# Seven half-block products for the first feed-forward product, mixed with the second over four hidden tiles

## The chip, the cores and the metric

The kernel runs on one core of one Trainium2 chip. The metric is the device time of one execution in microseconds (us); less is better.

## What is computed

Two transformer blocks over 512 tokens with 1024 channels, all in float32. The part that the change rewrites is the feed-forward layer at the end of the first block:

```
h = rmsnorm(x, norm_mlp_w[l]) * (1.0 + sc2) + sh2
ff = jnp.square(jax.nn.relu(h @ mlp_w1[l])) @ mlp_w2[l]
x = x + g2 * ff
```

`mlp_w1` is 1024 x 4096 and `mlp_w2` 4096 x 1024. The gate `g2` is one of six vectors from `silu(c) @ ada_w + ada_b`. The second block, which follows, begins with a projection of the new `x` to the gate path's values (here called the V units), and divides by the row norm only afterwards.

## The kernel before

Everything is kept channels first: `xT`, `h_hi` and `h_lo` are [128 channels, 8 channel tiles, 512 tokens]. A float32 product is made of three products of a reduced type: each operand is split into a high part (rounded to fp32r) and a low part (the rest), and `three` (L419) issues high x high, high x low and low x high. A 128 x 1024 piece of weights is a unit. A unit takes this way: SP loads it into one of the four buffers of `raw`, ACT copies it to `w_hi` (`hi_unit`, L381 to 393), DVE subtracts to get `w_lo` (`lo_unit`, L395 to 405), and PE uses it in 24 matmuls of 128 x 512. `w_hi` and `w_lo` have four places as well, and units are made three ahead of PE (LEAD).

The feed-forward layer is 64 units, in two halves. In each half sixteen units of `mlp_w1` make sixteen hidden tiles: PE sums over the eight channel tiles into a PSUM bank, ACT applies the relu (L1609), DVE squares (L2322), ACT squares again rounded for `hid_hi` (L1612), DVE subtracts for `hid_lo` (L2332). Then sixteen units of `mlp_w2` multiply the sixteen hidden tiles into eight rows of output; DVE adds each row to `xT` with the gate (L2254). The first three units are taken together, channel tile by channel tile, since the rows of `h` are only just being made (`first_units`). During the first half DVE also sums the eight tiles of the second gate (L2328, 1024 wide, from two buffers `ada2` that SP fills), and after its first rows PE adds that sum over the partitions (L595, sixteen matmuls of one column).

In the last half each new row of `xT` is squared twice by ACT (L1562, L1567) and copied times a scale as `h_hi` of the next stage (L1569); DVE adds the two squares to their sums (L2260, L2264) and makes `h_lo` (L2268). PE needs all eight squares after the first V unit, for the statistics (L1084).

Every engine runs its program strictly in the order written; the waits are on counting semaphores. SP's loads are such a program too: loops of four `raw` loads and, in the first half, two gate tiles after every four.

Of the kernel before, what the change touches and what calls it, by code (L numbers as in the profile page):

```python
# [5 lines left out]
P = 128  # L6
ALU = mybir.AluOpType
# [81 lines left out]
U_V = U_FF + 64  # L89
# [9 lines left out]
X_OUT, X_FF, X_FIN, X_AO, X_BO = 8, 16, 32, 40, 56  # L99
# [3 lines left out]
V_NORMS = ((0, 1), (2, 3, 4), (5, 6, 7), ())  # L103

# [67 lines left out]
def build(nc, a, out):  # L172
    with ExitStack() as ctx:
# [153 lines left out]
        mean_made, cen_made, csq_made, var_made = sem("mean_made"), sem("cen_made"), sem("csq_made"), sem("var_made")  # L327
        croot_made, crs_made, cspread = sem("croot_made"), sem("crs_made"), sem("cspread")
        cn_made, csig_made = sem("cn_made"), sem("csig_made")
# [4 lines left out]
        o_made, osq_made, og_made = sem("o_made"), sem("osq_made"), sem("og_made")  # L334
        om_made, oroot_made, hrs_made, hspread = sem("om_made"), sem("oroot_made"), sem("hrs_made"), sem("hspread")
# [22 lines left out]
        n_made, n_hi_made = sem("n_made"), sem("n_hi_made")  # L358

# [3 lines left out]
        def raw_index(u):  # L363
            return arrival[("w", u)] if u < U_FF else u + N_ADA
# [16 lines left out]
        def hi_unit(act, u, i=0):  # L381
# [3 lines left out]
            if u >= RING:  # L385
                act.wait_ge(w_used, u - RING + 1 + RING * i)
            src, dst = raw[:, d % RING, :], w_hi[:, u % RING, :]
# [31 lines left out]
        def three(pe, dst, l_hi, l_lo, r_hi, r_lo, first, last, onto=False):  # L419
# [3 lines left out]
            return pe.matmul(dst, l_lo, r_hi, start=False, stop=last, skip_group_check=onto)  # L423

# [65 lines left out]
        def _(sp):  # L490
# [49 lines left out]
            def stream(base, count, source, gate_tiles=False):  # L540

                with sp.Fori(0, count // RING) as i:
# [8 lines left out]
                    for s in range(2 * gate_tiles):  # L551
                        sp.wait_ge(g2_used, s + 1 + 2 * i)
                        sp.dma_start(ada2[:, s, :], a["ada_w"][0][bass.ds(i * 2 * P + s * P, P), 5 * D:6 * D])\
                          .then_inc(side_in[s], 16)
# [6 lines left out]
            for half in range(2):  # L561
# [28 lines left out]
        def _(pe):  # L590
# [237 lines left out]
            def probs_v(b):  # L828
# [5 lines left out]
                elif b >= 2:  # L834
                    pe.wait_ge(cn_made, CVT)
                    pe.wait_ge(ob_made, b)
# [1926 lines left out]
```

## Time and profile before

| | |
|---|---|
| time, three runs | 1275.32 us median (1275.16 to 1275.36) |
| span of the profiled execution | 1272.2 us |
| PE busy | 1239.2 us, 97% of the span |
| DVE busy | 837.0 us, 66% |
| ACT busy | 580.9 us, 46% |
| POOL busy | 93.5 us, 7% |
| mean DMA rate | 116 GB/s |

The own time of the profiled execution is not given beyond its span; 1275.3 less 1272.2 leaves 3.1 us around the span. Times in the trace count from the span's start. PE is matmuls, PEld weight loads, which run beside them. A matmul's duration overlaps the next one's, so that the pace is read from the distance between starts.

### The profile page before, as it was taken

The numbers are of one execution on the slowest core, as the hardware profiler recorded it, in microseconds if no ns is written. First come the engines' busy times: TensorE is split into PE (matmuls) and PEld (weight loads), VectorE is DVE, ScalarE is ACT, GpSimd is POOL, SyncE is SP. The second block draws the span as 40 slices with busy tenths as digits, with TensorE's granted clock in tenths as the row PEclk, the third lists the DMA queues.
The fourth block names the chain that finished last, engine by engine and source line by source line (L and its number), as shares of the span: only waits on it lengthen the run. The fifth ranks groups of instructions, "written<-read, shape, count | busy, mean of one in ns | idle before, by whom it ended". The sixth has DMA issues, their size and how long they took to land.

```text
span 1272.2 us, 18645 instructions
## 1 busy us (share of the span) xinstructions
PE 1239.2 (97%) x6580; PEld 1014.3 (80%) x6580; DVE 837.0 (66%) x1270; ACT 580.9 (46%) x841; POOL 93.5 (7%) x144
## 2 busy tenths in 40 slices
PE   4999999999999999999999999999999999999998
PEld 3777778788888888888888888888888887777786
DVE  6889997857765333444444887665466668987822
ACT  3675445534444122433332655333233346978723
POOL 7022210000000000000000000110010000100000
PEclk9999999999999999999999999999999999999999
DMA  9688853426465333332333232334232232333321
GB/s 367 189 198 170 180 109 98 131 63 189 133 181 148 91 93 98 100 98 84 99 99 86 80 91 85 89 99 116 83 98 83 83 113 69 105 102 91 100 66 67
DMA packets 197981, 147.17 MB, mean 116 GB/s; under 512 B 6490, under 2 KB 178705, under 8 KB 197920
## 3 DMA queue, kind: packets, MB, share of 16 engines
q1 hardware_dynamic: 190448, 134.40, 35.4%
q0 software_dynamic: 6272, 10.91, 4.6%
q10 hardware_dynamic: 1200, 1.05, 0.3%
q8 instruction: 38, 0.62, 0.2%
q14 instruction: 23, 0.19, 0.0%
HBM read 135.59 MB, written 2.10 MB: 108 GB/s over the span
## 4 chain that ended last, share of the span: by engine, by line
PE 72%; DVE 16%; ACT 6%; issue 4%; DMA 1%; POOL 1%; DVEq 0%; ACTq 0%; SPq 0%; POOLq 0%
PE banks L421 22%; PE banks L423 22%; PE banks L422 22%; DVE w_lo L405 2%; ACT w_hi L393 2%; DVE score L1979 1%; DVE m L1976 1%; DVE xc L2513 1%; POOL e L2718 1%; DMA x_tok<-in_x 1%; DVE vh L2413 1%; DVE score L1962 1%; DMA hq<-in_ada_w 1%; PE banks L1119 1%; DVE sqb L1911 1%
## 5 line engine op out<-in xcount | busy, mean ns | idle before, releaser
L405 DVE TENSOR_TENSOR w_lo<-raw,w_hi 128x1024 fp32r<-128x1024 f32 x200 | 243.8, 1223 | 142.8 <-ACT w_hi L393 137.8
L421 PE MATMUL banks<-h_hi,w_hi 128*128 128x512 f32 x792 | 318.1, 402 | 2.3 <-DVE w_lo L405 0.8
L423 PE MATMUL banks<-h_hi,w_lo 128*128 128x512 f32 x792 | 309.0, 390 | 0.0
L422 PE MATMUL banks<-h_lo,w_hi 128*128 128x512 f32 x792 | 308.8, 390 | 0.0
L393 ACT ACTIVATE w_hi<-raw 128x1024 fp32r<-128x1024 f32 x200 | 209.6, 1052 | 195.4 <-PE banks L423 162.0
L421 PEld LDWEIGHTS banks<-h_hi,w_hi 128*128 128x128 f32 x792 | 148.8, 188 | 42.3 <-issue 8.3
L422 PEld LDWEIGHTS banks<-h_lo,w_hi 128*128 128x128 f32 x792 | 148.9, 188 | 33.4 <-issue 3.8
L423 PEld LDWEIGHTS banks<-h_hi,w_lo 128*128 128x128 f32 x792 | 148.8, 188 | 31.2
L421 PE MATMUL banks<-n_hi,w_hi 128*128 128x512 f32 x288 | 113.6, 395 | 0.9 <-DVE e L2475 0.9
L422 PE MATMUL banks<-n_lo,w_hi 128*128 128x512 f32 x288 | 112.3, 390 | 0.0
L423 PE MATMUL banks<-n_hi,w_lo 128*128 128x512 f32 x288 | 112.3, 390 | 0.0
L421 PE MATMUL banks<-hid_hi,w_hi 128*128 128x512 f32 x256 | 99.8, 390 | 0.0
L423 PE MATMUL banks<-hid_hi,w_lo 128*128 128x512 f32 x256 | 99.7, 390 | 0.0
L422 PE MATMUL banks<-hid_lo,w_hi 128*128 128x512 f32 x256 | 99.7, 390 | 0.0
L2718 POOL TENSOR_TENSOR e<-e 128x512 f32<-128x512 f32 x16 | 20.6, 1289 | 659.8 <-DVE e L2465 659.8
L421 PEld LDWEIGHTS banks<-n_hi,w_hi 128*128 128x128 f32 x288 | 54.2, 188 | 11.7 <-issue 1.1
L421 PE MATMUL banks<-w_hi,h_hi 128*128 128x512 f32 x160 | 63.3, 396 | 0.0
L423 PEld LDWEIGHTS banks<-n_hi,w_lo 128*128 128x128 f32 x288 | 54.1, 188 | 11.3
L422 PEld LDWEIGHTS banks<-n_lo,w_hi 128*128 128x128 f32 x288 | 54.2, 188 | 10.6
L423 PE MATMUL banks<-w_hi,h_lo 128*128 128x512 f32 x160 | 62.5, 390 | 0.0
L422 PE MATMUL banks<-w_lo,h_hi 128*128 128x512 f32 x160 | 62.4, 390 | 0.0
L2322 DVE TENSOR_TENSOR relu<-relu 128x512 f32<-128x512 f32 x32 | 22.1, 692 | 60.0 <-ACT relu L1609 60.0
(415 smaller groups left out, 1817.8 us busy)
## 6 DMA issues: line engine op xcount, KB each, us to landing
raw<-in_mlp_w SPq DMA_DIRECT2D x64, 512.0 KB, 3.9
raw<-in_a_w_in SPq DMA_DIRECT2D x48, 512.0 KB, 3.8
raw<-in_w_in SPq DMA_DIRECT2D x28, 512.0 KB, 4.4
raw<-in_ada_w SPq DMA_DIRECT2D x26, 512.0 KB, 4.6
raw<-in_b_w_in SPq DMA_DIRECT2D x24, 512.0 KB, 3.7
raw<-in_a_w_out SPq DMA_DIRECT2D x16, 512.0 KB, 3.7
raw<-in_b_w_out SPq DMA_DIRECT2D x12, 512.0 KB, 3.6
raw<-in_w_out SPq DMA_DIRECT2D x8, 512.0 KB, 4.3
```

Source lines behind the costliest of these rows:

```text
L393: act.activation(dst, src, ACT.Copy).then_inc(split_hi, 1)
L405: dve.tensor_tensor(dst, src, hi, ALU.subtract).then_inc(split_lo, 1)
L421: pe.matmul(dst, l_hi, r_hi, start=first, stop=False, skip_group_check=onto)
L422: pe.matmul(dst, l_hi, r_lo, start=False, stop=False, skip_group_check=onto)
L423: return pe.matmul(dst, l_lo, r_hi, start=False, stop=last, skip_group_check=onto)
L1119: last = pe.matmul(banks[:, 4 * (1 - cc) + 2, t * P:(t + 1) * P], vh[:, cc, t, :], wcT[:, bass.ds(i + 4 * half, 1), :].rearrange("p g t -> ...
L1911: dve.scalar_tensor_tensor(sqb[:, k % 2, :], xT[:, k, :], scale(k), per_token, ALU.mult, ALU.mult)\
L1962: ins = dve.scalar_tensor_tensor(score[b][:, :], relus[:, i, 0:n], w, score[b][:, :], ALU.mult, ALU.add)
L1976: found[b] = chain.step(dve.max(m8[:, b - 1, :], score[b][:, :]))
L1979: replaced[b] = chain.step(dve.match_replace(score[b][:, :], m8[:, b - 1, :], score[b][:, :], TAKEN))
L2322: dve.tensor_tensor(relu2[:, j % 2, :], relu[:, j % 2, :], relu[:, j % 2, :], ALU.mult)\
L2718: pool.tensor_tensor(e0[:, cc, :], e0[:, cc, :], e1[:, cc, :], ALU.mult).then_inc(ugp_made, 1)
```

## The change

The first product of the feed-forward layer is rewritten for hidden tiles 6 to 31. Two neighbouring tiles are a pair, 3 to 15. Their product with `h` is cut into halves: the tokens into two of 256, the input channels into two of four tiles, the outputs are the two tiles. Instead of eight half-block products there are seven (Winograd's form of Strassen's product): on sums of weights S1 to S4 and on sums of `h` called T1 to T4 (`t_hi`, `t_lo`). A part is one such product: 12 matmuls of 128 x 256. Some sums of products grow in PSUM, and for those that serve twice ACT copies the state between (a snapshot, L1894), and DVE adds it to a bank later (L2665, `block`).

The second product, in blocks of four hidden tiles by one output row (a `down` item, 12 matmuls of 128 x 512), is mixed in. A pair is eleven items: part 1, part 2, down, part 5, down, part 6, down, part 7, down, part 3, part 4. Six tiles at the start stay whole, and the last twelve down items follow the last pair. The core of the tables:

```
WHOLE = 6
FORM = {1: "A11", 2: "A12", 3: "S4", 4: "A22", 5: "S1", 6: "S2", 7: "S3"}
for _p in range(FIRST_PAIR, PAIR_END):
    ITEMS += [("part", _p, 1), ("part", _p, 2), _down[0], ("part", _p, 5), _down[1], ("part", _p, 6), _down[2],
              ("part", _p, 7), _down[3], ("part", _p, 3), ("part", _p, 4)]
    RAWS += [("w1", 2 * _p), ("w1", 2 * _p + 1)] + [("w2", _down[_n][1], _down[_n][2] // 2) for _n in (0, 2)]
```

`w_hi` and `w_lo` are now eight half places (slots) of 512 columns. At the turn of an item ACT and DVE first make the slots that the item before it has freed (`slot_hi`, `slot_lo`), seven ahead, and then do the item's own work. POOL, which had almost nothing to do here, makes the T sums and the S sums (`wsums`).

```diff
+            for item, now in made_at():
+                for what in now:
+                    slot_hi(act, what)
+                kind, g = item[0], item[1]
+                if kind == "whole":
+                    used(act, item)
...
+                    squared(g)
+                elif kind == "part":
+                    i = item[2]
+                    if (g, i) == (FIRST_PAIR, 1):
+                        form_highs()
+                    if i in (1, 5, 6):
+                        snap(g, i, {1: 0, 5: 1, 6: 2}[i])
```

PE's waits of a part:

```diff
+                pe.wait_ge(f_lo, SLOT[item] + 1)
+                if i == 1 and p < FIRST_PAIR + 2:
+                    pe.wait_ge(evac, E_FF + 3 * (p % 2) + 3)
...
+                if i in T_OF and p == FIRST_PAIR:
+                    pe.wait_ge(ff_added, T_OF[i] + 1)
...
+                if i == 7:
+                    pe.wait_ge(ff_copied, snap_count(p, 3))
...
+                if i == 4:
+                    pe.wait_ge(ff_added, added(p, 2))
```

SP's loads, where `raw_free` waits for the low parts of the last slot made from a buffer, and for S4 of a `mlp_w1` buffer:

```diff
-            for half in range(2):
-                stream(U_FF + 32 * half, 16,
...
+            for m, what in enumerate(RAWS):
+                if m < RING:
+                    sp.wait_ge(split_lo, U_FF - RING + m + 1)
+                else:
+                    raw_free(m - RING)
...
+                for t in {3: (0, 1), 4: (2,), 5: (3,), 6: (4,), 7: (5,), 8: (6,), 9: (7,)}.get(m, ()):
+                    sp.wait_ge(g2_used, t + 1)
+                    sp.dma_start((ada_a, ada_b)[t % 2][:, :], a["ada_w"][0, t * P:(t + 1) * P, 5 * D:6 * D]).then_inc(side_in[t % 2], 16)
```

DVE's work at the items of a pair and at the end:

```diff
+                if kind == "whole":
+                    if g:
+                        hidden_low(g - 1)
+                    gate_tile(g)
...
+                        if g == FIRST_PAIR:
+                            hidden_low(WHOLE - 1)
+                            gate_tile(6)
+                            gate_tile(7)
+                            form_lows((0, 1))
...
+                elif item == ("down", 6, 4):
+                    hidden_low(HIDDEN - 2)
+                    hidden_low(HIDDEN - 1)
+                    dve.wait_ge(h_ready, H_HID + HIDDEN)
+                    dve.memset(relu2[:, 0, :], 0.0).then_inc(sq2_added, 2)
+                elif g == 7:
+                    last_rows(item[2])
```

`last_rows(j)` is the row's work of before: five of the last eight rows now follow each other after one down item each, the last three after two. The rest of the diff merges semaphores of earlier stages and unrolls loops. `mlp_w2` tiles are loaded as 128 x 4 x 256.

SP's queue of loads at the start of the layer. Before, in a loop over four turns (here the fourth weight load of a turn, `raw`, and the gate tiles behind it, `ada`):

```order
L549 ISA [waits split_lo]
L549 DMA raw<-in_mlp_w 128x8x128
L552 ISA
L553 ISA [waits g2_used]
L553 DMA ada<-in_ada_w 128x1024
L552 REGISTER_ALU
L553 ISA [waits g2_used]
L553 DMA ada<-in_ada_w 128x1024
L542 REGISTER_ALU
```

and with the change:

```order
L753 DMA raw<-in_mlp_w 128x8x128 [waits f_lo]
L756 DMA ada_b<-in_ada_w 128x1024 [waits g2_used]
L753 DMA raw<-in_mlp_w 128x8x128 [waits f_lo]
L756 DMA ada_a<-in_ada_w 128x1024 [waits g2_used]
L753 DMA raw<-in_mlp_w 128x8x128 [waits f_lo]
L756 DMA ada_b<-in_ada_w 128x1024 [waits g2_used]
L753 DMA raw<-in_mlp_w 128x4x256 [waits f_lo]
L756 DMA ada_a<-in_ada_w 128x1024 [waits g2_used]
L753 DMA raw<-in_mlp_w 128x4x256 [waits f_lo]
```

A gate tile's load, with its wait for DVE, now stands between each two weight loads (here from the load of whole tile 5 on, to the second `mlp_w2` tile).

ACT's program from the turn of whole tile 3 to that of tile 5, with the change:

```order
L568 ACTIVATE w_hi<-raw 128x512 [waits raw_in1,f_used] x2
L1915 ACTIVATE zt<-banks 128x512 [waits f_used]
L1876 ACTIVATE zt<-zt 128x512 [waits evac]
L1882 ACTIVATE hid_hi<-zt 128x512 [waits relu_sq]
L568 ACTIVATE w_hi<-raw 128x512 [waits raw_in3,f_used]
L568 ACTIVATE w_hi<-wsums 128x512 [waits ff_summed,f_used]
L1915 ACTIVATE zt<-banks 128x512 [waits h_ready,f_used]
L1876 ACTIVATE zt<-zt 128x512 [waits evac]
L1882 ACTIVATE hid_hi<-zt 128x512 [waits relu_sq]
L568 ACTIVATE w_hi<-raw 128x512 [waits raw_in3,f_used]
L568 ACTIVATE w_hi<-wsums 128x512 [waits ff_summed,f_used]
L1915 ACTIVATE zt<-banks 128x512 [waits h_ready,f_used]
```

Before, one copy of a unit stood ahead of each relu (L1609); now the relu of tile 4 stands behind a slot from the first `mlp_w2` tile (`raw_in3`), and that of tile 5 behind two more.

DVE's program in a pair with the change, from the turn of its third down item to that of part 4:

```order
L577 TENSOR_TENSOR w_lo<-raw,w_hi 128x512 [waits f_hi] x2
L2668 SCALAR_TENSOR_TENSOR xT<-banks,mod,xT 128x512 [waits ff_x,f_used]
L577 TENSOR_TENSOR w_lo<-wsums,w_hi 128x512 [waits f_hi]
L2665 TENSOR_TENSOR zt<-banks,snaps 128x256 [waits ff_copied,f_used]
L577 TENSOR_TENSOR w_lo<-raw,w_hi 128x512 [waits f_hi]
L2668 SCALAR_TENSOR_TENSOR xT<-banks,mod,xT 128x512 [waits ff_x,f_used]
L577 TENSOR_TENSOR w_lo<-wsums,w_hi 128x512 [waits f_hi]
L2665 TENSOR_TENSOR zt<-banks,snaps 128x256 [waits ff_copied,f_used]
```

The first L577 here makes the next pair's first down slot, and the first L2665 is what part 4 waits for. Before, a unit of 24 matmuls had one L405 and, in the second product, one L2254 for each two units.

## Rows read from the trace of the kernel before

**Rows 1.** The page: the span and the busy time of each engine
```profile
span 1272.2 us, 18645 instructions
...
PE 1239.2 (97%) x6580; PEld 1014.3 (80%) x6580; DVE 837.0 (66%) x1270; ACT 580.9 (46%) x841; POOL 93.5 (7%) x144
```
**Rows 2.** The page: the chain that ended last, by engine
```profile
PE 72%; DVE 16%; ACT 6%; issue 4%; DMA 1%; POOL 1%; DVEq 0%; ACTq 0%; SPq 0%; POOLq 0%
```
**Rows 3.** Timeline of PE (start, duration): layer's first matmul, gate columns, first after the layer
```profile
324.23 0.47 PE L421 MATMUL banks<-h_hi,w_hi 128*128 128x512 f32 x1 [0.20 <-issue]
...
416.80 1.84 PE L595 MATMUL banks<-ones,acc 128*128 128x1 f32 x16
...
674.32 0.39 PE L421 MATMUL banks<-w_hi,h_hi 128*128 128x512 f32 x1
```
**Rows 4.** Timeline of PE: the first and last of 23 matmuls of 512 columns
```profile
400.02 0.39 PE L422 MATMUL banks<-h_lo,w_hi 128*128 128x512 f32 x1
...
405.01 0.39 PE L423 MATMUL banks<-h_hi,w_lo 128*128 128x512 f32 x1
```
**Rows 5.** Timeline of PE: the first and last of 43 matmuls of 256 columns
```profile
197.65 0.28 PE L713 MATMUL banks<-w_hi,h_lo 128*128 128x256 f32 x1
...
202.68 0.28 PE L713 MATMUL banks<-w_hi,h_lo 128*128 128x256 f32 x1
```
**Rows 6.** Timeline of ACT and DVE at the layer's start
```profile
335.85 1.22 DVE L405 TENSOR_TENSOR w_lo<-raw,w_hi 128x1024 fp32r<-128x1024 f32 x1 [0.23 <-DVE scale L2314]
...
339.55 0.60 ACT L1609 ACTIVATE relu<-banks 128x512 f32<-128x512 f32 x1 [5.69 <-PE banks L423]
...
340.28 0.63 ACT L1612 ACTIVATE hid_hi<-relu 128x512 f32 x1
```
**Rows 7.** Groups by form, 320 to 700 us and POOL 300 to 900 (busy, mean ns)
```profile
L393 ACT ACTIVATE w_hi<-raw 128x1024 fp32r<-128x1024 f32 x68 | 71.6, 1052 | 96.9 <-PE banks L423 87.6 <-DMA raw<-in_mlp_w 9.3
L1612 ACT ACTIVATE hid_hi<-relu 128x512 f32 x32 | 20.3, 633 | 4.2
...
L405 DVE TENSOR_TENSOR w_lo<-raw,w_hi 128x1024 fp32r<-128x1024 f32 x68 | 83.2, 1224 | 63.8 <-ACT w_hi L393 61.1 <-DVE scale L2314 0.2 <-DVE mod L1859 0.2
L2332 DVE TENSOR_TENSOR hid_lo<-relu,hid_hi 128x512 f32 x32 | 22.1, 691 | 5.8 <-DVE relu L2322 3.1 <-ACT hid_hi L1612 2.7
L2328 DVE SCALAR_TENSOR_TENSOR acc<-ada,c_act,acc 128x1024 f32<-128x1024 f32 x8 | 10.2, 1279 | 0.0
...
L2718 POOL TENSOR_TENSOR e<-e 128x512 f32<-128x512 f32 x8 | 10.3, 1288 | 537.2 <-DVE e L2465 537.2
```
**Rows 8.** Two loads issued together: timeline of SP, and DMA issues (us to landing)
```profile
301.11 0.40 SPq L549 DMA_DIRECT2D raw<-in_mlp_w  x1
raw<-in_mlp_w SPq DMA_DIRECT2D x1, 512.0 KB, 4.1
...
301.78 0.38 SPq L549 DMA_DIRECT2D raw<-in_mlp_w  x1
raw<-in_mlp_w SPq DMA_DIRECT2D x1, 512.0 KB, 4.9
```
**Rows 9.** Timeline of DVE and PE at the last two rows of the layer
```profile
663.87 0.75 DVE L2254 SCALAR_TENSOR_TENSOR xT<-banks,mod,xT 128x512 f32 x1 [3.34 <-PE banks L423]
...
667.72 1.23 DVE L405 TENSOR_TENSOR w_lo<-raw,w_hi 128x1024 fp32r<-128x1024 f32 x1
...
674.67 0.75 DVE L2254 SCALAR_TENSOR_TENSOR xT<-banks,mod,xT 128x512 f32 x1 [3.27 <-PE banks L423]
...
677.04 0.69 DVE L2264 TENSOR_TENSOR relu<-relu 128x512 f32<-128x512 f32 x1
677.69 0.75 DVE L2268 SCALAR_TENSOR_TENSOR h_lo<-xT,scale,h_hi  x1
...
679.76 0.95 PE L1084 MATMUL banks<-ones_d,ssq 128*128 128x1 f32 x8
```
**Rows 10.** Engines in the stretch before the layer (PEclk is the granted clock)
```profile
318.00:322.00 4.00, 3.85 (x21) 3.73 (x22) 0.50 (x3) 0.26 (x1) 0.95 (x1) 0.66 0.07 6
```

More of the change, by code:

```diff
@@ new lines, in is_sum, with sum_at, sum_count, size_of @@
+        def is_sum(item):
+            return item[0] == "part" and FORM[item[2]][0] == "S"
+        def sum_at(name):
+            return wsums[:, S_ORDER.index(name), :]
+        def sum_count(p, name):
+            return N_TSUM + 4 * (p - FIRST_PAIR) + S_ORDER.index(name) + 1
+        def size_of(item):
+            return 2 if item[0] == "whole" or item == LAST_ITEM else 1
+        def in_slot(ring, item):
+            t = slot(ring, SLOT[item], 2 if item[0] == "whole" else 1)
+            return t.rearrange("p (k n) -> p k n", n=P) if item[0] == "down" else t
@@ new lines, in made_at @@
+        def made_at():
+            made, at = 2 * LEAD, 0
+            coming = [item for item in ITEMS if SLOT[item] >= made]
+            left = [(SLOT[item] + (2 if item[0] == "whole" else 1), item) for item in coming]
+            left += [(SLOTS_END + 2 * j + 2, ("value", j)) for j in range(LEAD)]
+            for item in ITEMS:
+                free = SLOT[item] + SLOTS
+                now = [what for end, what in left if made < end <= free]
+                made = max(made, free)
+                yield item, now
@@ L567, in _, with raw_free @@
-            wa = a["a_w_in_2"][0]
-            stream(U_V, 16, lambda i, j: (rows(wa, 2 * P * j, 2 * P * (j + 1))[:, :, bass.ds(i * 512 + A_WIDTH, 512)], 512))
+            def raw_free(m):
+                kind, g = RAWS[m][0], RAWS[m][1]
+                if kind == "w2":
+                    sp.wait_ge(f_lo, max(SLOT["down", g, 2 * RAWS[m][2] + n] + size_of(("down", g, 2 * RAWS[m][2] + n)) for n in range(2)))
+                elif g < WHOLE:
+                    sp.wait_ge(f_lo, SLOT["whole", g] + 2)
+                else:
+                    sp.wait_ge(f_lo, SLOT["part", g // 2, 4 if g % 2 else 2] + 1)
+                    sp.wait_ge(ff_summed, sum_count(g // 2, "S4"))
@@ L1039, in second_gate_columns @@
             def second_gate_columns():
                 pe.wait_ge(g2_used, KT + 2)
[L1041 to L1059 removed]
+                columns(lambda j: acc2[:, j * P:(j + 1) * P], 1)
@@ new lines, in _ @@
+            pe.wait_ge(x_new, X_FF)
+            for k in range(KT):
+                pe.wait_ge(h_ready, H_FF + k + 1)
+                for t in range(3):
+                    if k == 0:
+                        pe.wait_ge(f_lo, SLOT["whole", t] + 2)
+                    last = whole(t, k)
+                    if k == KT - 1:
+                        last.then_inc(f_used, 2)
+            for item in ITEMS[3:]:
+                if item[0] == "whole":
+                    t = item[1]
+                    pe.wait_ge(f_lo, SLOT[item] + 2)
+                    if t >= 4:
+                        pe.wait_ge(wsum_made, t - 3)
+                    for k in range(KT):
+                        last = whole(t, k)
+                    last.then_inc(f_used, 2)
+                elif item[0] == "part":
+                    part(item[1], item[2])
+                else:
+                    down(item[1], item[2])
+                if item == ("down", 0, 0):
+                    second_gate_columns()
```

492 lines of the change are left out of this document (368 added, 124 removed).

## The prediction

> **What bounds the kernel now.** I read the page first: PE is busy 97% of the span, DVE 66%, POOL 7% [rows 1], and the chain that ended last lies on PE for 72% [rows 2]. Then the layer on PE's timeline: from the first matmul at 324.23 to the next stage's first at 674.32 are 350.1 us, with the gate's sixteen small columns, 1.7 us, inside [rows 3]. Matmuls of 512 columns start every (405.01 - 400.02)/22 = 0.2268 us [rows 4]. 64 units x 24 x 0.2268 = 348.3, and 1.7 more make 350.0: PE never waits in this layer, all else is hidden. So work taken from PE counts in full, and every wait that the change brings to PE counts in full too. The second question decides this case, since ACT and DVE run strictly in order.
>
> **The gain on PE.** 256-column matmuls start every (202.68 - 197.65)/42 = 0.1198 us [rows 5], not half of 0.2268 (0.1134): about 0.013 us of each matmul does not shrink. 13 pairs had 13 x 48 = 624 matmuls of 512, 141.5 us; they get 13 x 84 = 1092 of 256, 130.8 us. Gain **10.7 us**, where the arithmetic saved would be an eighth of 141.5, 17.7. The rows were taken with weights streaming and here it is `h`; the ends are 0.1134 and 0.125, gains of 17.7 and 5.0, and I take the row of the same shape.
> The Trainium skill (TensorE: Matmul & The Clock Gate, section Wait — 56ns, not 53.3ns?) states a fixed 2.5 ns per warm matmul. By it the 624 and 1092 matmuls would cost 134.7 and 119.2 us, a gain of 15.4; the rows show 13 ns, and the measurement decides.
>
> **The start of the layer.** Known times: the low part of whole tile 3 is made at 335.85 to 337.07, and ACT reads whole tile 0 at 339.55, its next step starting 0.13 after the end of the one it needs [rows 6]. Durations: ACT 0.63 for 512 columns and 1.05 for 1024, DVE 0.69 and 1.22, a gate tile 1.28 [rows 7]. Two loads together: the second is issued 0.67 later and lands 4.9 after that, 5.6 after the first issue [rows 8]. Back to back, operations start up to 0.08 earlier than durations add up (677.04 + 0.69 against 677.69 [rows 9]). A load of weights now waits in SP's queue behind a gate tile's load, which waits for DVE's gate tile two before. Following the order:
> - Tile 0: relu, square, copy to 341.7; high part of tile 4 to 342.6, low to 343.9, hidden 0 low, gate tile 1 to 345.8. Only then gate load 3 and behind it weights of tile 6, landed 345.9 + 5.6 = 351.5.
> - ACT has meanwhile done tiles 1 and 2 and stands at the slots of tile 6: two highs to 352.7; DVE two lows, hidden 2, gate tile 3 to 355.4. Then gate load 5 and the first `mlp_w2` tile, landed 361.1.
> - ACT stands at that slot before the relu of tile 4: two highs, relu, square, copy, two highs, relu of tile 5, to 366.0. Part 1 of pair 3 waits for the relu of tile 5, while PE has finished tile 5 at 324.23 + 6 x 5.44 = 356.9. **Wait 9.1.**
> - Likewise gate tile 4 ends at 364.9, the next `mlp_w2` tile lands at 370.6, then high, two lows, hidden 5, gate tiles 6 and 7: 375.6. The gate columns stand behind the first down item, which would end 366.05 + 2.9 + 2.7 = 371.65. **Wait 4.0.**
> - DVE then has the T lows (four of 1024), a block, two slots and a row before the slot of part 4, done at 383.5. By the loop below, part 4 of pair 3 starts at 392.4; without waits it would be 356.9 + 1.7 (gate columns) + 6 x 1.44 (parts 1, 2, 5, 6, 7, 3) + 4 x 2.72 (downs) = 378.2. **Start in all 14.2.**
> Before the layer the granted clock was 0.66 of full in 318 to 322, that is partly 1.2 instead of 2.4 GHz, after PE had fallen to small matmuls [rows 10]. After a wait of 9 us I expect the same; most of its cost falls into the next wait, and I add 0.8.
> POOL's 24 T operations, at most 1.29 each for 512 columns [rows 7] and mostly of 256, end near 349 and cost nothing here: their first reader comes after 371. If POOL took twice as long, still nothing.
>
> **The loop over pairs.** PE needs 84 x 0.1198 + 48 x 0.2268 = 20.95 us a pair. ACT has some 12 us of work, DVE 13, so neither is full. But there is a circle. The slot of part 4 is the last reader of the pair's second `mlp_w1` buffer; when its low part is made (time a), SP loads the next pair's weights and behind them the `mlp_w2` tile. From a:
> 1. 0.15 and 5.6 for the second load [rows 8]: 5.75.
> 2. ACT high, 0.63. DVE, in order: low, row, low, block (part 4 of this pair waits for it, a + 8.85), low, row, low, block: four x 0.69, two x 0.75, two x 0.42.
> 3. ACT: relu, square, copy, slot, two half relus, square, copy, slot: 5.2. DVE: low, hidden, low, block, hidden, low, row, low (the new a): 5.3.
> Durations sum to 22.0; starts back to back take off 1.5, hand-overs between engines add 0.9: **21.4, against PE's 20.95**. So part 4 waits 0.4 a pair, eleven times, 4.4. The block of 256 columns and the snapshot have no row; 0.17 to 0.69 are the bounds, 0.42 the middle by DVE's slope (1.22 less 0.69 for 512). The circle so lies between 20.5 and 22.9, the cost between 0 and 21.
> For pair 15 the second load feeds a slot that ACT makes one turn earlier, ahead of the snapshot for part 7. It lands at a + 4.25, the snapshot ends at a + 5.3, part 7 starts 2.4 late.
> A POOL sum (1.29) follows the first load and is ready before its slot comes.
>
> **The end.** Let T be the end of part 4 of pair 15. ACT's relus, square and copy of tile 31 end at T + 4.2, behind a slot; DVE must make one more slot (whose high follows at T + 4.8) before the hidden lows 30 and 31, 6.15 and 6.8. PE wants them at T + 4.1. **Wait 2.2.**
> Then the rows. One row keeps DVE from 663.87 to 667.72, 3.85 us [rows 9], plus 0.65 for a slot; PE delivers the first five rows every 2.72 and the last three every 5.44. DVE's rows start at T + 8.1, 12.6, 17.1, 21.6, 25.5, 30.6, 35.7, 40.8 (with V units of 1.22 from the sixth). Its eighth row has its squares added 3.06 after its start [rows 9], at 43.8. PE ends at T + 34.9, does one V unit, 5.4, and needs the sums at 40.3. Before, there were 679.76 - 677.73 = 2.0 us to spare [rows 9]; now **a wait of 3.6**.
>
> **Sum.** 14.2 + 0.8 + 4.4 + 2.4 + 2.2 + 3.6 = 27.6 lost, 10.7 won: 16.9 slower. The profiled span is 3.1 us below the median 1275.3 of the runs, and I add to the median: **1292**.
> The renamed semaphores and the unrolled loops leave order and work as they are: I take nothing for them; rows 5 are unrolled code and show no gap.
>
> **Rivals.**
> A. *The slots run seven ahead and hide everything*: PE stays the bound. It decides if the `mlp_w2` tile lands before ACT stands at it, at the start by 354 instead of 361. For it: PE at 97% and DVE with a third of its time free [rows 1]. Against: the queue orders. Then 1275.3 - 10.7 plus 0 to 3 gives **1266**, faster.
> B. *The circle is heavy*: durations without overlap, 22.9 a pair: 11 x 1.5 = 16.5 more, **1309**.
> C. *Only the start waits*: the circle is 20.5 and DVE's rows catch up: less 4.4 + 2.4 + 3.6, **1282**.
> D. *A 256-column matmul is bound by its weight load of 0.188*: 1092 x 0.068 = 74 us more. Rows 5 had such loads and went at 0.12, so hardly.
> The same page of the Trainium skill, section Part 1: The HAM clock gate, has the clock fall to 1.2 GHz after an idle stretch. Rows 10 agree in kind. Were it to fall again in every pair's short wait, this would be worse than B; no row shows it for waits below 1 us.
>
> **How the numbers follow.** My forecast (1284 to 1300) 0.57; B 0.15; C 0.15; A 0.09; D 0.01; a mix near no change, where the start's chain is half as long and the rest hidden, 0.03. The range leaves out A and the outer half of B: 1278 to 1305. The bound for no change is 0.2%, 2.6 us, about what a measurement of this kernel can tell. Faster 0.09, same 0.03, slower 0.88.
>
> **What would show it.** In the changed profile: parts at 0.12 us a matmul; PE idle about 9 us before part 1 of pair 3, released by ACT's relu, and about 4 before the gate columns; a `mlp_w2` tile landing near 361; part 4 of each pair waiting some 0.4 us for DVE's block; PE waiting for `hid_lo` after the last pair and for the squares after the first V unit. I am wrong if PE goes through the first pair without a wait, or if a pair takes 20.95.

## The result, and the profile after

The changed kernel takes 1300.7 us (median of 4 runs, 1296.9 to 1301.9) against 1275.3 before in the same job: ratio 1.019, 95% interval 1.0175 to 1.0209. That is 25.4 us slower, where 16.9 were forecast; 1300.7 lies inside the range of 1278 to 1305. The page, with the chain by engine:

```profile
span 1299.0 us, 19391 instructions
...
PE 1240.9 (96%) x7048; PEld 1034.9 (80%) x7048; DVE 906.1 (70%) x1418; ACT 645.2 (50%) x1026; POOL 195.4 (15%) x220
...
PE 54%; DVE 23%; ACT 9%; issue 7%; DMA 6%; POOL 1%; ACTq 0%; DVEq 0%; SPq 0%; POOLq 0%
```

PE's share of the chain fell from 72% [rows 2] to 54%, DVE's rose from 16% to 23%. PE's waits (us in total, times, longest), those in the layer:

```profile
PE banks L484 <- DVE zt L2665: 11.1, 9, 3.0
PE banks L484 <- ACT zt L1915: 8.7, 1, 8.7
...
PE banks L790 <- DVE acc L2652: 2.1, 1, 2.1
...
PE banks L484 <- DVE w_lo L577: 1.6, 1, 1.6
PE banks L484 <- DVE hid_lo L2659: 1.4, 1, 1.4
```

Before, PE had no wait in the layer. L1915 is ACT's relu of a whole tile, L2665 DVE's `block`, L2652 the gate tile; whom the 1.6 us really wait for is told below, at pair 15. Timeline of PE and ACT after (start, duration, idle before):

```profile
327.16 0.47 PE L484 MATMUL banks<-h_hi,w_hi 128*128 128x512 f32 x1
...
364.11 0.63 ACT L568 ACTIVATE w_hi<-raw 128x512 fp32r<-128x512 f32 x1 [6.52 <-DMA raw<-in_mlp_w]
...
368.74 0.55 PE L484 MATMUL banks<-h_hi,w_hi 128*128 128x256 f32 x1 [8.68 <-ACT zt L1915]
...
379.05 0.49 PE L790 MATMUL banks<-ones,acc 128*128 128x1 f32 x3 [2.13 <-DVE acc L2652]
...
706.80 0.95 PE L1352 MATMUL banks<-ones_d,ssq 128*128 128x1 f32 x8
```

From the layer's first matmul to the statistics (706.80 above, 679.76 in [rows 9]) are 379.6 us; before, 679.76 - 324.23 = 355.5. I call this the **layer length**: it grew by **24.1**. The layer also starts 2.9 later (327.16 against 324.23 [rows 3]), which the experiments will show to be no part of the change. Behind the statistics the two kernels agree to 0.2 (1299.0 - 706.8 = 592.2; 1272.2 - 679.8 = 592.4).

The pair is where the expected time and the measured one part. In 400 to 640 us neither ACT nor DVE ever waits for POOL in this profile; what POOL does there is to run beside DVE. One pair, timeline of DVE and POOL after:

```profile
589.20 0.68 DVE L577 TENSOR_TENSOR w_lo<-raw,w_hi 128x512 fp32r<-128x512 f32 x1
594.57 1.30 DVE L577 TENSOR_TENSOR w_lo<-raw,w_hi 128x512 fp32r<-128x512 f32 x1 [4.68 <-ACT w_hi L568]
595.79 0.74 DVE L2668 SCALAR_TENSOR_TENSOR xT<-banks,mod,xT 128x512 f32<-128x512 f32 x1
596.46 1.11 DVE L577 TENSOR_TENSOR w_lo<-wsums,w_hi 128x512 fp32r<-128x512 f32 x1
597.49 0.41 DVE L2665 TENSOR_TENSOR zt<-banks,snaps 128x256 f32<-128x256 f32 x1
...
592.59 1.29 POOL L3128 TENSOR_TENSOR wsums<-raw 128x512 f32<-128x512 f32 x1 [16.50 <-DMA raw<-in_mlp_w]
594.03 1.29 POOL L3128 TENSOR_TENSOR wsums<-wsums,raw 128x512 f32<-128x512 f32 x1
595.27 1.74 POOL L3128 TENSOR_TENSOR wsums<-raw 128x512 f32<-128x512 f32 x1
596.98 1.72 POOL L3128 TENSOR_TENSOR wsums<-raw,wsums 128x512 f32<-128x512 f32 x1
```

A low of 512 columns takes 0.68 where POOL stands, and 1.11 to 1.43 beside POOL's sums (1.53 once, at 461.8); POOL's sums stretch too, from 1.29 to 1.74. The row (L2668) and the block (L2665), whose first operand is in PSUM, keep 0.74 and 0.41. My sum had every duration at the value that it has alone.

### The profile page after: what moved, and what is told of

The parts are those of the page before. It is cut to its first block, busy times and chain, and to the rows that moved or that the text cites. A ratio compares the mean times of both kernels' runs of the same rounds, so it can differ in the third digit from the quotient of the medians.

```text
span 1299.0 us, 19391 instructions
## 1 busy us (share of the span) xinstructions
PE 1240.9 (96%) x7048; PEld 1034.9 (80%) x7048; DVE 906.1 (70%) x1418; ACT 645.2 (50%) x1026; POOL 195.4 (15%) x220
## 4 chain that ended last, share of the span: by engine, by line
PE 54%; DVE 23%; ACT 9%; issue 7%; DMA 6%; POOL 1%; ACTq 0%; DVEq 0%; SPq 0%; POOLq 0%
PE banks L484 16%; PE banks L486 16%; PE banks L485 16%; DMA raw<-in_mlp_w 4%; DVE w_lo L577 4%; DVE w_lo L468 2%; ACT w_hi L456 2%; ACT w_hi L568 1%; DVE xT L2668 1%; DVE score L2301 1%; DVE m L2298 1%; DVE xc L2902 1%; ACT zt L1876 1%; DVE score L2284 1%; DVE zt L2665 1%
## 5 line engine op out<-in xcount | busy, mean ns | idle before, releaser
L484 PE MATMUL banks<-h_hi,w_hi 128*128 128x512 f32 (+1 forms) x740 | 283.9, 384 | 10.0 <-ACT zt L1915 8.7
L486 PE MATMUL banks<-h_hi,w_lo 128*128 128x512 f32 (+1 forms) x740 | 274.5, 371 | 0.0
L485 PE MATMUL banks<-h_lo,w_hi 128*128 128x512 f32 (+1 forms) x740 | 274.2, 371 | 0.0
L468 DVE TENSOR_TENSOR w_lo<-raw,w_hi 128x1024 fp32r<-128x1024 f32 x136 | 165.5, 1222 | 88.9 <-ACT w_hi L456 86.5
L456 ACT ACTIVATE w_hi<-raw 128x1024 fp32r<-128x1024 f32 x136 | 142.2, 1051 | 100.0 <-PE banks L486 78.2
L577 DVE TENSOR_TENSOR w_lo<-raw,w_hi 128x512 fp32r<-128x512 f32 (+1 forms) x109 | 93.3, 866 | 113.5 <-ACT w_hi L568 113.3
L486 PEld LDWEIGHTS banks<-h_hi,w_lo 128*128 128x128 f32 x740 | 141.8, 192 | 23.5
L568 ACT ACTIVATE w_hi<-raw 128x512 fp32r<-128x512 f32 (+1 forms) x109 | 70.5, 648 | 98.1 <-DMA raw<-in_mlp_w 70.2
L3136 POOL TENSOR_TENSOR e<-e 128x512 f32<-128x512 f32 x16 | 20.6, 1289 | 364.1 <-DVE e L2854 364.1
L484 PE MATMUL banks<-t_hi,w_hi 128*128 128x256 f32 x208 | 60.2, 289 | 11.1 <-DVE zt L2665 11.1
L3128 POOL TENSOR_TENSOR wsums<-raw 128x512 f32<-128x512 f32 x26 | 38.5, 1479 | 205.3 <-DMA raw<-in_mlp_w 205.3
```

The source lines that it names most:

```text
L456: act.activation(dst, src, ACT.Copy).then_inc(split_hi, 1)
L468: dve.tensor_tensor(dst, src, hi, ALU.subtract).then_inc(split_lo, 1)
L484: pe.matmul(dst, l_hi, r_hi, start=first, stop=False, skip_group_check=onto)
L485: pe.matmul(dst, l_hi, r_lo, start=False, stop=False, skip_group_check=onto)
L568: act.activation(in_slot(w_hi, item), src, ACT.Copy).then_inc(f_hi, size_of(item))
L577: dve.tensor_tensor(in_slot(w_lo, item), src, in_slot(w_hi, item).bitcast(F32), ALU.subtract).then_inc(f_lo, size_of(item))
```

## The experiments

Times are medians; "before" ran in the same job each time (1275.3 to 1276.5). The layer length is read in each profile as above: first matmul of the layer to the first of the statistics.

| kernel | time us | ratio to before, 95% interval | layer length over before's 355.5 |
|---|---|---|---|
| changed | 1300.7 | 1.019 [1.0175, 1.0209] | 24.1 |
| load order | 1285.7 | 1.008 [1.0059, 1.0093] | 9.3 |
| gate loads | 1298.4 | 1.017 [1.0155, 1.0189] | 21.6 |
| narrow sums | 1284.1 | 1.006 [1.0042, 1.0077] | 9.3 |
| all three | 1280.8 | 1.004 [1.0021, 1.0049] | 5.7 |
| + end | 1282.6 | 1.005 [1.0037, 1.0068] | 5.6 |
| shift on ACT, alone | 1300.5 | 1.019 [1.0176, 1.0212] | 24.7 |
| + shift on ACT | 1282.4 | 1.005 [1.0036, 1.0064] | 3.6 |
| + late columns | 1280.2 | 1.003 [1.0015, 1.004] | 2.7 |
| later columns | 1282.0 | 1.005 [1.0035, 1.0063] | 5.4 |
| before, POOL busy | 1275.2 | 0.999 [0.9977, 1.0] | 0.3 |
| no sums | 1277.9 | 1.001 [1.0001, 1.0024] | 0.5 |
| T sums on DVE | 1282.3 | 1.005 [1.0036, 1.0068] | 5.3 |

**Load order.** From pair 4 on both `mlp_w2` tiles are loaded ahead of the pair's second `mlp_w1` tile.

```diff
-    RAWS += [("w1", 2 * _p), ("w1", 2 * _p + 1)] + [("w2", _down[_n][1], _down[_n][2] // 2) for _n in (0, 2)]
+    RAWS += [("w1", 2 * _p)] + _w2 + [("w1", 2 * _p + 1)]    # from pair 4 on
```

> From pair 4 on, SP loads a pair's weights in the order first mlp_w1 tile, both mlp_w2 tiles, second mlp_w1 tile, so that the mlp_w2 tile for the next down slot no longer stands behind the load that waits for the slot of part 4. Theory of the circle (load, ACT high, DVE lows, block, relu chain, back to the slot of part 4): the first link shrinks from the landing of a second load at a + 5.8 to that of a first at a + 4.2 and one POOL sum, and the DVE low and row ahead of the block are done meanwhile; the block ends near a + 7.7 instead of a + 9.9. The period falls below PE's 20.95, the waits of part 4 (11.1 us in the profile of the change) and that of pair 15 (1.65) go, all but one or two: 1288 us (1285 to 1291). Rival, that DVE is short of time in a pair because of POOL's sums and the load has no part in it: the waits stay near 1 us a pair, 1299 to 1301.

1285.7, inside the expectation. All the waits on L2665 are gone, and that of pair 15 with them. PE's first matmul of part 4, of pair 3 and of pair 14, eleven pairs apart:

```profile
396.20 0.28 PE L488 MATMUL banks<-t_hi,w_hi 128*128 128x256 f32 x1
...
627.64 0.28 PE L488 MATMUL banks<-t_hi,w_hi 128*128 128x256 f32 x1
```

so a pair takes PE 231.44/11 = 21.04 us where it waits for nobody. The lows still take 0.79 and 0.89 us on the average, beside POOL. So 15 us of the 25 hang on where this load stands.

**Gate loads.** The loads of gate tiles 2 and 3 stand behind the first `mlp_w2` tile, those of 4 to 7 behind the second (the expectation names only the first).

```diff
-                for t in {3: (0, 1), 4: (2,), 5: (3,), 6: (4,), 7: (5,), 8: (6,), 9: (7,)}.get(m, ()):
+                for t in {3: (0, 1), 8: (2, 3), 9: (4, 5, 6, 7)}.get(m, ()):
```

> Gate tiles 2 to 7 are loaded behind the first mlp_w2 tile instead of one between each two weight loads; nothing else moves. Theory that the start waits for a load in SP's queue: ACT no longer stands at that mlp_w2 slot (6.5 us in the profile of the change), and PE's 8.7 us ahead of part 1 of pair 3 shrink. If the load is the only cause, to about 1 us: 1291 us. If POOL's T sums, which ended at 360.5 and were followed by S1 at 361.7, are next in line (ACT makes the slot of S1 ahead of the relu of tile 4), the wait only shrinks to 5 or 6 us: 1296 to 1298. I expect the second.

1298.4, 0.4 over the upper edge. PE's wait ahead of part 1 of pair 3 fell only from 8.7 to 6.4, as expected: ACT no longer stood for the load, but 9.1 us, until 362.6, for POOL's first S sum, which stands behind the T sums. The short waits of the pairs stayed (11.0 us in ten).

**Narrow sums.** From pair 4 on POOL adds 8 columns of each S sum instead of 512 (the rest of the sums is left out, so the layer's result differs); the loads keep the order of the change.

```diff
-                    pool.tensor_tensor(sum_at(name), left, right, op).then_inc(ff_summed, 1)
+                    w = TOK if p == FIRST_PAIR else 8
+                    pool.tensor_tensor(sum_at(name)[:, 0:w], left[:, 0:w], right[:, 0:w], op).then_inc(ff_summed, 1)
```

> From pair 4 on POOL makes its four S sums on 8 columns instead of 512 (the rest of the sums keeps the values of pair 3, so the layer's result is another; all waits stay). Theory that POOL and DVE slow each other when both run (DVE lows of 512 columns took 1.1 to 1.4 us beside a sum against 0.69 alone, three a pair in the circle, 1.8 us): those lows return to 0.69, the circle to 21 or so, the waits of part 4 to 0 to 0.5 us a pair: 1289 us (1287 to 1292). Rival, the circle is long because of the load alone: DVE's lows stay as they are or gain nothing, 1298 to 1301.

1284.1: 5 us below the 1289 expected and 3 below the lower edge, and the most telling run. The groups of DVE by form in 400 to 640 us, first the changed kernel (count, busy, mean ns, idle before):

```profile
L577 DVE TENSOR_TENSOR w_lo<-raw,w_hi 128x512 fp32r<-128x512 f32 x76 | 64.4, 860 | 78.7 <-ACT w_hi L568 78.7
L577 DVE TENSOR_TENSOR w_lo<-wsums,w_hi 128x512 fp32r<-128x512 f32 x42 | 32.6, 777 | 19.6 <-ACT w_hi L568 19.6
```

and with narrow sums:

```profile
L577 DVE TENSOR_TENSOR w_lo<-raw,w_hi 128x512 fp32r<-128x512 f32 x81 | 54.7, 687 | 77.4 <-ACT w_hi L568 77.4
L577 DVE TENSOR_TENSOR w_lo<-wsums,w_hi 128x512 fp32r<-128x512 f32 x46 | 31.6, 687 | 21.5 <-ACT w_hi L568 21.5
...
L3129 POOL TENSOR_TENSOR wsums<-raw 128x8 f32<-128x8 f32 x22 | 4.5, 203 | 222.7 <-DMA raw<-in_mlp_w 222.7
```

Every low is at 0.687 and the waits on L2665 are gone here as well, though the load still stands where it stood and takes as long (issued 512.34, landed 517.18, for one). Part 4 of pairs 3 and 14 starts at 396.28 and 627.72, again 21.04 us a pair. Either edit alone breaks the circle: it was over PE's 21.04 only with both the late load and the stretched lows in it. This run shortens POOL's own work as well as what it does to DVE. Two things speak for the second: in the changed kernel neither ACT nor DVE waited for POOL in the pairs (SP did, but for a load that was there before ACT needed it), and the run with POOL busy, below, shows the stretching by itself.

**All three.** Load order, gate loads, and POOL makes the S sums of pair 3 after half of the T sums.

```diff
+            t_sums(0)
+            t_sums(1)
+            s_sums(FIRST_PAIR)
+            t_sums(2)
+            t_sums(3)
```

> The order of loads of e1, the gate loads of e2, and POOL makes the S sums of pair 3 after half of its T sums, so that ACT does not wait for S1 at the start. Full result. Theory: the circle's waits go (12.5 us), the wait ahead of part 1 of pair 3 shrinks to 1 or 2 us (7 us less, and with it the 10 us at half clock that followed, some 4 us): 1277 us (1273 to 1283). Rival, that T sums on POOL come next in line and parts 5 to 4 of pair 3 wait for them as long as before: 1283 to 1288.

1280.8, inside the expectation. The wait ahead of part 1 fell from 8.7 to 0.8, and 7.9 us appeared at the gate columns instead: DVE is busy without a pause from 343.9 to 371.2, so its list at the start is the next bound.

**End.** Hidden lows 30 and 31 ahead of the slot that stood in front of them.

```diff
+                if item == ("down", 6, 4):
+                    hidden_low(HIDDEN - 2)
+                    hidden_low(HIDDEN - 1)
                 for what in now:
                     slot_lo(dve, what)
```

> The version of all three edits (load order, gate loads, POOL's sums of pair 3 between those of T), and DVE makes the lows of hidden tiles 30 and 31 ahead of the slot that stood in front of them. If TensorE's wait of 1.4 us for hid_lo at the end of the layer is on the path, it goes and nothing takes its place: 1279.4 (1277 to 1283), 1.4 below the version without the edit. Rival: the path at the end is the statistics' (rows on DVE), and the 1.4 us come back there: 1280.8.

1282.6: no gain, as the rival had it, though above its 1280.8 too. Of the 1.8 us over the version without the edit, 0.7 is in the kernel before as well, whose median in this job was 1276.5 against 1275.8. The 1.4 us for `hid_lo` came back as a wait at the statistics, for which the rows on DVE come last, and in this profile a stretch at half clock followed (PEclk, third from the end, is 0.66; columns as in [rows 10]):

```profile
686.59 1.02 PE L1356 MATMUL banks<-ones_d,ssq 128*128 128x1 f32 x8 [1.24 <-DVE ssq L2683]
...
688.00:693.00 5.00, 5.00 (x18) 4.03 (x18) 3.16 (x7) 1.40 (x3) 0.00 (x0) 0.66 0.34 105
```

This stretch is not bound to the wait: two later versions wait as long at the same place, and their profiles have none (late columns, 1.2 us, and T sums on DVE, 1.4).

**Shift on ACT, alone.** In the changed kernel ACT, idle for half of each tile while `h` is made, adds the shift to `hx` in place; POOL's 24 T operations become 16 of 256 columns.

```diff
+            def shift_x(k):
+                act.wait_ge(h_ready, H_FF + k + 1)
+                act.activation(hx[:, k, :], hx[:, k, :], ACT.Identity, bias=mod[:, 3 * KT + k:3 * KT + k + 1])\
+                   .then_inc(ff_shifted, 1)
...
-                pool.tensor_scalar(hx[:, k + 4, :], hx[:, k + 4, :], sh[:, k + 4:k + 5], None, ALU.add).then_inc(ff_summed, 1)
-                pool.tensor_scalar(b12, b12, sh[:, k:k + 1], None, ALU.add).then_inc(ff_summed, 1)
```

> Changed kernel, with one edit: the shift of hx is added in place by ACT, which is idle for half of each tile at the layer's start, so that POOL's sums for T are 16 additions of 256 columns and no TENSOR_SCALAR. Theory (the start is bound by the load behind the gate loads, and POOL's work only lengthens DVE's operations a little): T sums end near 340 instead of 360.5, DVE's gate tiles come 1 to 3 us sooner, and with them the load for which ACT stands; the ten waits of the pairs stay: 1297 (1293 to 1300). Rival (POOL's T sums set the start): the 8.7 us ahead of the first part nearly go: 1291.

1300.5: no gain, half a microsecond over my own upper edge. POOL's T sums end at 351.6 instead of 360.5 (I had expected 340), and then POOL and ACT stand for the loads (POOL until 358.3, ACT until 364.0, where it had stood until 364.1). So the loads bound the start here: with POOL done 9 us sooner, what PE waited for came no sooner. The comparison is not quite clean, since the layer starts 1.6 us earlier in this profile and yet the load lands when it did.

**Shift on ACT, added to all three and the end.**

> All three edits, the end edit and ACT's shift together. In the version of three DVE has no idle time from 343.9 to 371.7 and TensorE waits 7.9 us for the gate tiles; at the durations that DVE's operations have without POOL beside them (0.69 for 512 columns, 1.28 for a gate tile) the same list is about 5.5 us shorter. Theory (contention with POOL): wait at the gate columns 2.4 instead of 7.9, a little less time at the half clock: 1273 (1270 to 1277). Rival (DVE's list waits for loads): the wait stays at 6 to 8 us, 1279.

1282.4, a miss beyond the rival too: the wait at the gate columns fell from 8.0 to 6.8 only. POOL ended its T sums at 362.5 instead of 368.2, but up to there DVE's operations were as long as before. The layer is 2.0 shorter, but the time does not show it; this profile too has half clock behind the statistics.

**Late columns.** As the last, and the gate columns and the last two gate tiles stand behind the second down item.

```diff
-                if item == ("down", 0, 0):
+                if item == ("down", 0, 1):
                     second_gate_columns()
```

> As the version with all five edits, and TensorE's gate columns stand behind the second item of the second product instead of the first, with the last two gate tiles behind the forms of T on DVE. TensorE has 4 us of work (a part and an item) before it needs the gate tiles: wait 0 there, 1271 (1268 to 1275). Rival: the forms of T, which that part needs, come no sooner than the gate tiles did, and the wait only changes its name: 1273, as without the edit.

1280.2, a miss: 5 us over the upper edge and 7 over the rival, both of which were reckoned from the 1273 that the version before did not reach. Against the 1282.4 that it did take, the edit gave the 2 us expected of it in the time, though only 0.9 of them in the layer length. The waits are as the rival had it, under another name: 4.2 us for `t_lo` and 1.5 for the gate tiles, against 6.8. DVE at the start:

```profile
347.62 1.78 DVE L2672 TENSOR_TENSOR hid_lo<-zt,hid_hi 128x512 fp32r<-128x512 f32 x1
349.33 2.31 DVE L2665 SCALAR_TENSOR_TENSOR acc<-ada_b,c_act,acc 128x1024 f32<-128x1024 f32 x1
351.56 2.31 DVE L582 TENSOR_TENSOR w_lo<-raw,w_hi 128x1024 fp32r<-128x1024 f32 x1
```

These take 0.69, 1.28 and 1.22 alone [rows 7].

**Later columns.** As the last, and the gate columns behind part 6, gate tile 1 in DVE's idle time ahead of the first relu; the end as in the change.

```diff
+                    if g != 1:
+                        gate_tile(g)
+                    if g == 0:
+                        gate_tile(1)
```

> Load order, gate loads, POOL's sums of pair 3 between those of T, ACT's shift; the gate columns now behind part 6 of pair 3, the second gate tile made in DVE's idle time ahead of the first relu; the end of the layer as in the changed kernel. Theory (DVE's list at the start is the bound, and some 2.3 us of it can go into its idle stretch of 3.4 us): of the waits of 4.2 us for t_lo and 1.5 us for acc that the version before showed, 2 us and none remain: 1276.5 (1274 to 1279). Rival (the forms of T wait for the highs and the sums, not for DVE's place): 4.2 us stay, and 1279.

A miss, 1282.0, and over the rival: waits of 3.6 (`t_lo`), 2.6 (gate tiles), 1.1 (the row that the late columns hold up) and, as the end edit is not in, 1.4 for `hid_lo`. The tile moved out of the crowd, but its neighbours took its place beside POOL.

**Before, POOL busy.** The kernel before with 100 additions that nobody needs, from the gate columns on. ACT also waits for the last of them ahead of the next stage's roots, long after it is done (590.9).

```diff
+            pool.wait_ge(g2_used, KT + 2)
+            for n in range(100):
+                chain.link(pool.tensor_tensor(ada2[:, 1, 0:TOK], ada2[:, 0, 0:TOK], ada2[:, 0, TOK:], ALU.add))
```

> Kernel before, with 100 additions of 128x512 that nobody needs on POOL, one behind the other from the gate columns (416.8 us) on, and nothing else changed. Theory (POOL and DVE slow each other): DVE's lows of 1024 columns take 1.22 us on the average before, and 1.6 to 2.3 us while POOL works; POOL's additions take 1.3 us where DVE is idle and up to 2.3 us beside it; ACT and TensorE keep their durations; as DVE is busy for half of the time there, TensorE never waits and the time stays: 1275.5 (1274 to 1277). Rival (the longer DVE operations of the changed kernel come from somewhere else, such as loads or SBUF addresses): 1.22 us throughout.

As the theory said. Groups by form, first 425 to 560 us, with POOL at work:

```profile
L2714 POOL TENSOR_TENSOR ada<-ada 128x512 f32<-128x512 f32 x80 | 131.6, 1645 | 6.3
L405 DVE TENSOR_TENSOR w_lo<-raw,w_hi 128x1024 fp32r<-128x1024 f32 x25 | 49.9, 1994 | 26.9 <-ACT w_hi L393 25.9
L393 ACT ACTIVATE w_hi<-raw 128x1024 fp32r<-128x1024 f32 x25 | 26.4, 1056 | 67.5 <-PE banks L423 67.5
```

then 590 to 660 us, without:

```profile
L405 DVE TENSOR_TENSOR w_lo<-raw,w_hi 128x1024 fp32r<-128x1024 f32 x14 | 17.1, 1220 | 8.3 <-ACT w_hi L393 7.9
```

The same line of the same execution goes from 1.22 to 1.99 us, POOL's addition from 1.29 [rows 7] to 1.65, ACT stays at 1.06, and PE never waits for an operand in the layer. Single lows lay between 1.25 and 2.31.

This profile also settles the 2.9 us ahead of the layer. Its program is that of before up to there, and yet (engines in 260 to 280 us: PEclk is third from the end)

```profile
327.11 0.77 PE L421 MATMUL banks<-h_hi,w_hi 128*128 128x512 f32 x1
...
260.00:280.00 20.00, 20.00 (x115) 17.68 (x112) 5.25 (x9) 4.63 (x9) 0.00 (x0) 0.83 0.08 27
```

The layer starts at 327.1, with PE at 0.83 of its clock in that stretch, where the profile of before had 1.00. So a later start comes by chance of an execution, of either program; the first matmul lay between 324.7 and 327.9 in the profiles of the variants.

**No sums.** The version with late columns, all of POOL's additions on 8 columns (the rest of the forms left out, so the layer's result differs).

```diff
-                    pool.tensor_tensor(sum_at(name), left, right, op).then_inc(ff_summed, 1)
+                    pool.tensor_tensor(sum_at(name)[:, 0:8], left[:, 0:8], right[:, 0:8], op).then_inc(ff_summed, 1)
```

> The version with the gate columns behind the second item of the second product (1280.2), with all of POOL's additions on 8 columns instead of 256 and 512 (the forms of T and S beyond are wrong, so the layer's result is left out of the comparison; two memsets of POOL stand ahead of them). What is left of the change's cost when the forms' sums cost nothing: DVE's operations from 346 to 363 us keep 0.69 and 1.28 us and its list is 7.3 us shorter, TensorE's waits of 4.2 and 1.5 us fall under 1: 1275 (1272 to 1277), the time of the kernel before or a little under it. Rival (DVE's list is too long for TensorE without POOL too): 3 us of waits stay: 1278.

1277.9, where the rival had it: the wait for `t_lo` is gone, one of 3.3 for the gate tiles stays, and DVE now stands 1.3 us for a gate tile's load. Even with sums for nothing this version does not beat the kernel before: 5.5 us of waits are left in its layer and a stretch at half clock. No version did; the best with a right result takes 1280.2.

**T sums on DVE.** DVE makes half of the T sums in its idle stretch.

> The version with the gate columns behind the second item (1280.2), with the sums for T of the first two of four row groups made by DVE, in its idle 3.4 us ahead of the first relu (8 operations of 0.42 us), and POOL's eight others ahead of its sums for pair 3. Theory (contention): POOL is done near 353 instead of 363 and nine operations of DVE behind that are 0.5 us shorter each; TensorE's waits of 5.7 us fall to about 2: 1277 (1274 to 1280). Rival (DVE has no room for more): what POOL gives back DVE pays in its own list: 1280.

1282.3, worse than the rival. Timeline of DVE and POOL:

```profile
340.64 0.95 DVE L2717 TENSOR_TENSOR t_sum<-hx 128x256 f32<-128x256 f32 x1
...
345.61 1.51 DVE L2718 TENSOR_TENSOR t_sum<-hx 128x256 f32<-128x256 f32 x1
...
343.92 1.48 POOL L3156 TENSOR_TENSOR wsums<-raw 128x512 f32<-128x512 f32 x1
```

The eight operations took 0.85 to 1.51 us, not 0.42, because POOL worked at the same time, and PE waited 3.4 us for a low of the whole tiles, which now stood behind them, and 3.3 for the gate tiles.

## Why the prediction was right or wrong

The sign was right, and so were the two places where most is lost; the sum was 7.2 us short in the layer and 8.5 in the medians. Which loss is the largest was wrong: the pairs cost as much as the start, not a third of it. The range held partly by luck, since terms that came out too high (the end, the gate columns) made up for some of what was lost in the pairs. Step by step, all within the layer:

- **The gain on PE**, 10.7: nearly right. Without waits a pair takes 21.04 us (load order, narrow sums) against 20.95 forecast and, before, 96 x 0.2268 = 21.77; 13 pairs gain 9.5. The missing 0.09 a pair is in the down items, whose 12 matmuls take 2.75 us between parts, not 2.72. The 13 ns per matmul that do not shrink, from [rows 5], hold in this code: the parts run at 0.120 per matmul. By the 2.5 ns of the Trainium skill (TensorE: Matmul & The Clock Gate, section Wait — 56ns, not 53.3ns?) the gain would have been an estimated 15.4; the measurement decides against it.
- **The start**, 14.2 and 0.8 for the clock: right in the sum, and in part by luck. ACT stood for the `mlp_w2` load until 364.1, forecast 361.1 plus the 2.9 of the later start; PE waited 8.7 (forecast 9.1) and 2.1 at the gate columns (forecast 4.0); part 4 of pair 3, for which I had 1 us more, did not wait. What was too much there the clock took (columns as in [rows 10]):

```profile
363.50:368.70 5.20, 0.00 (x0) 0.00 (x0) 3.92 (x5) 4.49 (x9) 2.00 (x2) 0.53 0.01 2
368.70:373.40 4.70, 4.66 (x22) 4.70 (x23) 2.75 (x4) 1.18 (x2) 0.00 (x0) 0.50 0.85 247
380.40:383.60 3.20, 3.20 (x19) 3.20 (x19) 3.20 (x5) 0.22 (x1) 0.00 (x0) 0.57 0.00 0
```

  PE worked at 0.50 of its clock, its 1.2 GHz level, behind the long idle time, and for most of the third stretch again, behind the second idle time and the small gate columns: (4.7 + 3.2)/2 = some 4 us, absorbed in part by the wait at the gate columns. Part 4 of pair 3 began at 396.5, against 378.2 + 2.9 without waits: 15.4 in all, forecast 15.0. POOL's T sums ended at 360.5 and not near 349, since its TENSOR_SCALAR took up to 3.06 us where I had 1.29 as the most; behind the load that landed at 364.0 this did not show.
  [Rows 10], which I read as agreeing with an idle stretch, show none: PE is busy 3.85 of the 4 us, on small matmuls. And the fall of the clock in every pair's short wait, which I had held open, did not come: of the ten waits of the pairs one, of 3.0 us, had a stretch at half clock behind it, the others, of up to 1.7 us, had none.
- **The circle, the step that failed**: "21.4, against PE's 20.95", and "eleven times, 4.4". Part 4 of pairs 3 and 14 began at

```profile
396.46 0.28 PE L484 MATMUL banks<-t_hi,w_hi 128*128 128x256 f32 x1
...
642.61 0.36 PE L484 MATMUL banks<-t_hi,w_hi 128*128 128x256 f32 x1 [1.05 <-DVE zt L2665]
```

  so a pair took 246.15/11 = 22.4, and the term is 246.15 - 11 x 20.95 = 15.7, of which 1.0 is PE's own pace of 21.04. In the pair shown above, with a = 588.0, the second load landed at a + 5.8 (forecast 5.75), and up to there the chain was right. But DVE's list behind it ended at a + 9.9 instead of a + 8.85, since its lows took 1.1 to 1.4 us beside POOL's sums. I wrote that a POOL sum "is ready before its slot comes", which is so, and never asked what it does to DVE while it runs. The narrow sums show the other half of the error: with every low at 0.69 and the load where it was, a pair takes PE's own 21.04, so at the durations alone the circle is not the 21.4 that I had but at most 21.04, and the stretched lows make the difference. One pair is its own case: its load took 7.25 us to land (461.08) where the others took 4.8 to 5.4, PE waited 3.0 us, and behind it came a half-clock stretch at 466 to 469, which is 1.7 us of the 15.7.
- **Pair 15**, 2.4: this wait did not come, and another did. The snapshot for part 7 was done at 659.2 and PE went into part 7 without a pause; the 1.6 us stand ahead of the pair's first down item:

```profile
648.19 0.36 ACT L1933 ACTIVATE zt<-banks 128x256 f32<-128x256 f32 x1
...
648.81 0.47 PE L484 MATMUL banks<-hid_hi,w_hi 128*128 128x512 f32 x1 [1.65 <-DVE w_lo L577]
...
660.00 0.28 PE L484 MATMUL banks<-t_hi,w_hi 128*128 128x256 f32 x1
```

  The profile names the low that ended just before, but that one is for a slot several items on; the slot of this item had been ready since before 643. What was still due is ACT's relu of the pair before (L1933, done at 648.55), whose bank this item writes and which stands behind DVE's last block. That the number is near 2.4 is luck.
- **The hidden lows**, 2.2: 1.4.
- **The statistics**, 3.6: nothing. DVE's rows took 3.94 us with a slot in them, not 4.5, 3.34 without, and 4.76 beside a V unit, not 5.1. I had added 0.65 for the slot to 3.85; in that row DVE stood 1.01 us for ACT's square, here 0.70. The last square was added at 706.6 and PE wanted it at 706.8. The run with the end edit shows how near this term was: 1.4 us less ahead of it made it a wait of 1.2.

15.4 + 15.7 + 1.6 + 1.4 = 34.1, less 10.7, makes 23.4 of the 24.1 measured; the 10.7 stands here as forecast, since the term of the pairs already holds most of what it was too high.

"If POOL took twice as long, still nothing" was right for the start of this kernel (the shift on ACT gained nothing), and misleading: in the pairs POOL's work had no reader that waited, yet with the late load it cost up to 14.8 us of layer length, the 24.1 less the 9.3 that the narrow sums left. Rival B (a circle of 22.9, 1309) had the right place and another reason, starts that do not overlap; the 22.4 measured lie nearer to it than to my 21.4. Rival A needed both loads and POOL out of the way; in the run without sums, where they mostly are, the waits that are left still eat the gain.

The stretched operations are those with both inputs in SBUF; the row and the block, with one in PSUM, are not. The Trainium skill says just this (SBUF — State Buffer, section Who interferes with whom): a VectorE instruction with two SBUF inputs contends with a GpSimd instruction that reads SBUF, and contention between the two engines is an exclusive lock. The runs agree with the first: 1.22 against 1.99 us for the low, 0.74 and 0.41 unchanged for the row and the block. In the 131.6 us of POOL's 80 additions DVE had 25 lows of 1.22 and 20 operations of 0.69 to do, 44.3 us; with 80 x (1.29 - 0.20), 0.20 being what an addition of 8 columns takes, they add up to 131.5. This is an estimate from rows; it fits exclusion and does not prove it, since that these 0.20 us do not exclude DVE is assumed. I had not weighed this rule against POOL's new work.

What stays open: the share of the clock in the difference between medians, since stretches at half clock come and go between executions, and whether an order of DVE's list exists that hides the first pair.

## What to carry to other kernels

When work goes to an idle engine, ask whether it has a reader that waits, and also whom it slows while it runs: additions on POOL stretched DVE's subtractions by 63% (1.22 to 1.99) though neither waited for the other. A loop that is within a few per cent of the bound engine's pace must be costed with its neighbours at work; here 0.4 us over PE's pace on paper became 1.3, and either of two small edits brought it to nothing. A wait's name in a profile is that of the last event before it: check that this event is one that the code waits for. An edit that takes matmul columns away needs the fixed part of each matmul in its sum, and a layer in which PE never waits has no slack to pay for the forms.

## What the runs showed of the hardware

- DVE operations with two inputs in SBUF and POOL additions in SBUF slow each other: 1.22 to 1.99 us on the average for a DVE subtraction of 128x1024, 1.29 to 1.65 for a POOL addition of 128x512; ACT's copies stay at 1.06, and DVE operations with one input in PSUM at 0.74 and 0.41.
- POOL's TENSOR_SCALAR of 128x512 took 1.6 to 3.1 us at this start, DVE beside it for the most part, where ACT does the same in 0.71; no run shows it without DVE beside it.
- PE worked at half its clock for 5 us behind an idle time of 8.7 us, for 3 us behind 2.1 us of idle time and sixteen one-column matmuls, and, in some executions, between 269 and 276 us, during or behind 32 one-column matmuls and no idle time: two profiles of the same program up to there start the layer at 324.2 and 327.1.
